# Two-layer trunk: x1's first half turned by way of DRAM, mixing products moved into layer 0, out-projection by halves

**Profiler page.** The page is one execution under the profiler, slowest core; times in us unless marked ns, Lnnn a source line. Parts: engine busy times, 40 slices in busy tenths (PEclk is TensorE's granted clock), DMA queues, the critical chain, the costliest instruction groups (busy, mean ns, idle before and its releaser), DMA issues.

```text
span 410.6 us, 5548 instructions
## 1 busy us (share of the span) xinstructions
PE 406.3 (99%) x2058; PEld 347.2 (85%) x2058; DVE 306.4 (75%) x406; ACT 237.6 (58%) x429; POOL 34.0 (8%) x45
## 2 busy tenths in 40 slices
PE   8999999999999999999999999999999999999996
PEld 8989889898888888888888888888888888888885
DVE  2979996978998856666836989569896699955622
ACT  4845553433735635677737797477875779646310
POOL 0167000000000000121000310010100200000000
PEclk9999999999999999999999999999999999999999
DMA  7996769765469975368895598995989879890002
GB/s 254 387 356 216 255 227 322 283 206 204 134 239 334 329 215 183 104 204 222 283 315 185 176 292 263 314 295 170 285 253 314 281 229 293 276 323 1 2 0 102
DMA packets 57610, 95.70 MB, mean 233 GB/s; under 512 B 9968, under 2 KB 19568, under 8 KB 57584
## 3 DMA queue, kind: packets, MB, share of 16 engines
q1 hardware_dynamic: 56720, 94.29, 72.1%
q10 hardware_dynamic: 864, 1.07, 0.8%
HBM read 84.07 MB, written 11.27 MB: 232 GB/s over the span
## 4 chain that ended last, share of the span: by engine, by line
PE 99%; DVE 0%; issue 0%
PE acc L744 26%; PE acc L746 26%; PE acc L745 26%; PE acc L767 3%; PE acc L789 3%; PE acc L788 3%; PE acc L786 3%; PE aux L879 2%; PE acc L808 1%; PE aux L744 1%; PE aux L745 1%; PE aux L746 1%; PE aux L897 1%; PE aux L898 1%; PE aux L896 1%; PE aux L878 1%
## 5 line engine op out<-in xcount | busy, mean ns | idle before, releaser
L956 DVE TENSOR_TENSOR w_lo<-raw,w_hi 128x2048 fp32r<-128x2048 f32 x65 | 147.9, 2281 | 25.5 <-ACT w_hi L474 25.5
L474 ACT ACTIVATE w_hi<-raw 128x2048 fp32r<-128x2048 f32 x64 | 121.9, 1912 | 46.1 <-PE acc L746 25.1
L744 PE MATMUL acc<-w_hi,hT_hi 128*128 128x512 f32 x320 | 127.9, 400 | 0.0
L746 PE MATMUL acc<-w_hi,hT_lo 128*128 128x512 f32 x320 | 124.8, 390 | 0.0
L745 PE MATMUL acc<-w_lo,hT_hi 128*128 128x512 f32 x320 | 124.6, 389 | 0.0
L746 PEld LDWEIGHTS acc<-w_hi,hT_lo 128*128 128x128 f32 x320 | 60.1, 188 | 12.9
L745 PEld LDWEIGHTS acc<-w_lo,hT_hi 128*128 128x128 f32 x320 | 60.2, 188 | 12.0
L744 PEld LDWEIGHTS acc<-w_hi,hT_hi 128*128 128x128 f32 x320 | 60.2, 188 | 11.8
L744 PE MATMUL acc<-w_hi,aT_hi 128*128 128x512 f32 x144 | 57.0, 396 | 0.0
L746 PE MATMUL acc<-w_hi,aT_lo 128*128 128x512 f32 x144 | 56.1, 390 | 0.0
L745 PE MATMUL acc<-w_lo,aT_hi 128*128 128x512 f32 x144 | 56.1, 389 | 0.0
(11 more groups left out here) (139 smaller groups left out, 478.6 us busy)
## 6 DMA issues: line engine op xcount, KB each, us to landing
raw<-in_w_in_dram SPq DMA_DIRECT2D x46, 1024.0 KB, 7.2
raw<-in_w_out_dram SPq DMA_DIRECT2D x16, 1024.0 KB, 5.8
raw<-in_w_pool_dram SPq DMA_DIRECT2D x4, 1024.0 KB, 8.2
wide<-between SPq DMA_DIRECT2D x32, 128.0 KB, 5.7
between<-wide SPq DMA_DIRECT2D x8, 512.0 KB, 2.8
p_between<-p_blocks SPq DMA_DIRECT2D x12, 192.0 KB, 4.3
p_blocks<-p_between SPq DMA_DIRECT2D x48, 48.0 KB, 2.6
raw<-in_w_in_dram SPq DMA_DIRECT2D x8, 256.0 KB, 6.6
```

Source lines behind the costliest of these rows:

```text
L474: act.activation(w_hi[:, slot, :], raw[:, slot, :], ACT.Copy).then_inc(hi_made, 1)
L744: pe.matmul(a, shi, whi, start=first and k == 0, stop=False)
L746: ins = pe.matmul(a, slo, whi, start=False, stop=last and k == GK - 1)
L956: dve.tensor_tensor(w_lo[:, slot, :], raw[:, slot, :], w_hi[:, slot, :].bitcast(F32), ALU.subtract).then_inc(w_split, 1)
```

**Timings so far.**

| | before |
|---|---|
| median of three runs | 412.37 us |
| the profiled execution, time | 412.54 us |
| its span | 410.6 us |
| TensorE matmul busy | 406.3 us, 99% |
| VectorE busy | 306.4 us, 75% |
| ScalarE busy | 237.6 us, 58% |
| DMA, share of 16 engines | 72.1% in the main queue |
| longest wait of TensorE on another engine | 1.0 us |
| start to start of two w_hi conversions, each released by TensorE (114.67 and 120.11) | 5.44 us |
| second tile of u, group 3, evacuated by VectorE, released by TensorE | from 92.83 us |
| y0_lo of the last quarter on VectorE | 140.59 to 142.78 us |

**Task.**

```python
def pool_layer(x, norm_g, w_in, w_pool, pool_scale, w_out):
    h = rms_norm(x, norm_g)
    u, z = jnp.split(h @ w_in, 2, axis=-1)
    y = pool_mixer(u, w_pool, pool_scale) * jax.nn.silu(z)   # per group: mixed = pooled @ w_pool[g]
    return x + y @ w_out                                     # this is x1, 256 x 1024

def moba_layer(x, norm_g, w_in, q_norm, k_norm, w_out):
    h = rms_norm(x, norm_g)                                  # needs x1, transposed for TensorE
    q, k, v, z = jnp.split(h @ w_in, 4, axis=-1)
...
    return x + (o * jax.nn.silu(z)) @ w_out
```

**Change tried.** Mixing products 1 and 2 go into groups 2 and 3, between u and z, and product 3 directly behind z of group 3. The out-projection computes half 0 completely and then half 1. The first half of x1 is transposed in 32x32 blocks by VectorE, stored to DRAM and fetched; the second half is still transposed by TensorE. The transfer of x into xs moves from behind the fetch of y0's quarter 0 to behind that of quarter 2. Conversions of y0 move to other places in the order of ScalarE and VectorE. The diff, cut to its core:

```diff
-OUT0_ORDER = [(0, 0), (1, 0), (0, 1), (1, 1), (0, 2), (0, 3), (1, 2), (1, 3)]
+OUT0_ORDER = [(half, q) for half in range(2) for q in range(GROUPS)]
-LAYER0.insert(LAYER0.index(("z", 1, 0)), ("mix", 0, 0))
-LAYER0 += [("mix", g, 0) for g in range(1, GROUPS)]
+for g in range(1, GROUPS):
+    LAYER0.insert(LAYER0.index(("z", g, 0)), ("mix", g - 1, 0))
+LAYER0 += [("mix", GROUPS - 1, 0)]
-MIX_BANKS = (2, 0, 1, 3)
+MIX_BANKS = (2, 3, 2, 3)
...
                     if n == LAST_OF["mix", g] + 7:
                         store_y0(g)
-                    if n == LAST_OF["mix", g] + 8:
+                    if n == LAST_OF["mix", g] + (8 if g < GROUPS - 1 else 7):
                         fetch_y0(g)
-                        if g == 0:
+                        if g == 2:
                             sp.dma_start(xs[:, :, :], x[0].rearrange("(t p) n -> p t n", p=P)).then_inc(x_landed, 16)
+            def store_x1():
+                sp.wait_ge(x1_blocked, TT)
+                store_blocks(between[3 + GROUPS], x1_blocks, x1_stored)
+            def fetch_x1():
+                sp.wait_ge(x1_stored, 16)
+                fetch_blocks(qkT[:, 0].rearrange("p h s -> p (h s)"), between[3 + GROUPS], x1T_landed)
...
+                if i == 3:
+                    store_x1()
+                if i == 4:
+                    fetch_x1()
...
 # ScalarE
+                if g == GROUPS - 1:
+                    y0_hi(0)
                 static_hi(GRANULE["u", g, 0] + 4)
...
+                if g == GROUPS - 1:
+                    y0_hi(1)
                 for t in range(TT):
                     layer0_ready(act, t, "z", g)
...
+            def h1_hi():
+                act.wait_ge(x1T_landed, MOVED)
+                for f in range(HPG):
+                    ins = act.activation(hT_hi[:, f, :].rearrange("p (t a i) -> p t a i", t=TT, i=Q), x1T[:, :, f],
+                                         ACT.Copy, scale=gains[:, KD + f:KD + f + 1])
...
+            y0_hi(2)
+            for n in range(LAST_OF["z", GROUPS - 1] + 5, N_L1 + 3):
+                if n == N_OUT0 + 5:
+                    y0_hi(3)
+                if n == N_L1 + 1:
+                    h1_hi()
+                static_hi(n)
+                if n == N_L1:
+                    x1_squares(0)
...
 # TensorE
-                if g == 1:
-                    mix(0, None)
+                if g > 0:
+                    mix(g - 1, (y0_made, 1) if g == 3 else None)
...
-            for g in range(1, GROUPS):
-                mix(g, ((u_made, TT * GROUPS), (gate_made, TT * GROUPS), None, None)[MIX_BANKS[g]])
+            mix(GROUPS - 1, (y0_made, 2))
...
                 pe.wait_ge(y_split, 2 * (q + 1))
-                granule(n, n % RING, half, (y0_made, MIX_BANKS.index(half) + 1), aT_hi, aT_lo, GK * q, first=q == 0,
-                        last=q == 3)
-                if (half, q) == (1, 2):
-                    turn_x1(0)
+                granule(n, n % RING, half, ((u_made, TT * GROUPS), (gate_made, TT * GROUPS))[half], aT_hi, aT_lo, GK * q,
+                        first=q == 0, last=q == 3)
...
 # VectorE
+                if g == GROUPS - 1:
+                    y0_lo(0)
                 n = GRANULE["u", g, 0] + 4
                 weight_lo(n, n % RING)
...
+                if g == GROUPS - 1:
+                    y0_lo(1)
                 n = GRANULE["z", g, 1] + 4
                 weight_lo(n, n % RING)
...
+            def x1_turn():
+                for t in range(TT):
+                    dve.wait_ge(x1_made, t + 1)
+                    dve.transpose(x1_blocks.rearrange("p (b t h i) -> p t h b i", b=P // Q, t=TT, i=Q)[:, t],
+                                  xs[:, t, 0:COLS].rearrange("p (h b i) -> p h b i", b=P // Q, i=Q)).then_inc(x1_blocked, 1)
...
+            y0_out(GROUPS - 1)
+            for n in range(LAST_OF["mix", GROUPS - 1] + 4, N_L1 + 3):
+                if n == N_OUT0 + 4:
+                    y0_lo(2)
+                if n == N_OUT0 + 5:
+                    y0_lo(3)
+                if n == N_OUT0 + 7:
                     x1(0)
+                    x1_turn()
+                if n == N_L1 + 1:
+                    h1_lo()
                 weight_lo(n, n % RING)
```

More of the change, by code:

```diff
@@ L210, in bass_hybrid_trunk @@
         x1_made = sem("x1_made")
+        x1_blocked, x1_stored, x1T_landed = sem("x1_blocked"), sem("x1_stored"), sem("x1T_landed")
         qkv_out = [sem("q_out"), sem("k_out"), sem("v_out")]
@@ L225, in bass_hybrid_trunk @@
         dve_chain, pool_chain = sem("dve_chain"), sem("pool_chain")
-        between = [nc.dram_tensor(f"between{i}", (P, TT * COLS), F32, kind="Internal").ap() for i in range(3 + GROUPS)]
+        between = [nc.dram_tensor(f"between{i}", (P, TT * COLS), F32, kind="Internal").ap() for i in range(3 + GROUPS + 1)]
         p_between = [nc.dram_tensor(f"p_between{h}", (P, 3 * P), F32, kind="Internal").ap() for h in range(HPG)]
         block = ctx.enter_context(nc.Block())
-        y0_blocks = [buf.rearrange("p a b -> p (a b)")[:, 0:TT * COLS] for buf in
-                     (xs[:, :, :], qkT[:, 0], qkT[:, 1], ysb[:, 0])]
+        xs_halves = [xs[:, :, :].rearrange("p t n -> p (t n)")[:, i * TT * COLS:(i + 1) * TT * COLS] for i in range(2)]
+        y0_blocks = [xs_halves[0], xs_halves[1], xs_halves[0], ysb[:, 0].rearrange("p t n -> p (t n)")]
+        x1_blocks = y1_blocks
+        x1T = qkT[:, 0].rearrange("p h s -> p (h s)").rearrange("p (a t h i) -> p t h a i", a=P // Q, t=TT, h=HPG)
         y0T = [quarters[:, g].rearrange("p t n -> p (t n)").rearrange("p (a t h i) -> p t h a i", a=P // Q, t=TT, h=HPG)
@@ L522, in pooled_out, with y0_hi @@
                 act.activation(aT_hi[:, HPG * g:HPG * (g + 1), :], pooled, ACT.Copy).then_inc(pooled_hi, 1)
+            def y0_hi(g):
+                act.wait_ge(y0T_landed, MOVED * (g + 1))
+                for h in range(HPG):
+                    f = HPG * g + h
+                    ins = act.activation(aT_hi[:, f, :].rearrange("p (t a i) -> p t a i", t=TT, i=Q), y0T[g][:, :, h],
+                                         ACT.Copy, scale=gains[:, 2 * KD + f:2 * KD + f + 1])
+                    if h % 2:
+                        ins.then_inc(y_hi, 1)
             def layer0(g):
@@ L545, in _, with x1_squares @@
                 layer0(g)
[L547 to L558, removed]
-                for g in range(1, GROUPS):
-                    if n == LAST_OF["mix", g] + (7 if g > 1 else 6):
-                        y0_hi(g)
-            def h1_hi(half):
+            def h1_hi():
[3 more added lines that the diff above has]
+                                         ACT.Copy, scale=gains[:, KD + f:KD + f + 1])
+                    if f % 2:
+                        ins.then_inc(h_hi, 1)
+            def x1_squares(half):
                 for t in range(TT):
@@ L696, in layer1 @@
                 tanh_z(g, not attend)
-            h1_hi(1)
+            x1_squares(1)
+            for b in range(2):
+                turned_hi(hT_hi, HPG + 2 * b, 2 + b, (h_turned, b + 1), h_hi, gain=KD)
             act.wait_ge(rstd_made, 2)
@@ L1048, in y0_out @@
                 dve.wait_ge(y0_made, g + 1)
+                if g == 2:
+                    dve.wait_ge(y0_stored, 16)
                 blocks(y0_blocks[g], quarters[:, g]).then_inc(y0_blocked, 1)
@@ L1097, in _ @@
                 layer0(g)
[L1099 to L1105, removed]
             def x1(half):
@@ L1114, in x1, with h1_lo @@
                     ins.then_inc(x1_made, 1)
[L1116 to L1122, removed]
+            def x1_turn():
[3 more added lines that the diff above has]
+                                  xs[:, t, 0:COLS].rearrange("p (h b i) -> p h b i", b=P // Q, i=Q)).then_inc(x1_blocked, 1)
+            def h1_lo():
+                for f in range(HPG):
+                    if f % 2 == 0:
+                        dve.wait_ge(h_hi, f // 2 + 1)
+                    for t in range(TT):
+                        tile = slice(t * P, (t + 1) * P)
+                        ins = dve.scalar_tensor_tensor(hT_lo[:, f, tile].rearrange("p (a i) -> p a i", i=Q), x1T[:, t, f],
+                                                       gains[:, KD + f:KD + f + 1],
+                                                       hT_hi[:, f, tile].bitcast(F32).rearrange("p (a i) -> p a i", i=Q),
+                                                       ALU.mult, ALU.subtract)
+                    if f % 2:
+                        ins.then_inc(h_split, 1)
+            y0_out(GROUPS - 1)
[5 more added lines that the diff above has]
+                if n == N_OUT0 + 7:
                     x1(0)
+                    x1_turn()
+                if n == N_L1 + 1:
+                    h1_lo()
                 weight_lo(n, n % RING)
[L1125 to L1128, removed]
             x1(1)
@@ L1248, in layer1 @@
                 gate_z(g)
-            h1_lo(1)
+            for b in range(2):
```

(1 more changed line is left out.)

**Outcome.** The kernel now needs 1.0% more time.

The changed kernel takes 416.6 us (median of six runs, 414.95 to 418.62), against 412.43 us before (412.31 to 413.78, six runs). The ratio is 1.010, with a 95% interval of 1.0083 to 1.0117. The change costs 4.2 us. The forecast was 413.6 us.

What follows compares the result with a forecast made beforehand. The prediction took TensorE, busy 99% of the span, to bound the kernel: 412.4 us less 1.0 for the removed transposes plus 2.2 for two overlapping waits gives 413.6 us, 8 times in 10 between 411.5 and 415.2.

Steps and rivals of the forecast that it cites:

- TensorE bounds the kernel: Whole kernel: TensorE is busy 99% of the span, so only work taken from it or waits put in its way move the end.
- The eight transposes of x1's first half give back 1.0 us: TensorE, x1's first half: removing eight transposes saves 0.87 us, counted as 1.0 us with the pipe's restart.
- Mixing product 3 waits 0.5 us for aT_lo: Last mixing product, group 3: aT_lo comes 16.85 us after u, TensorE after 16.3 us, so it waits 0.5 us.
- The two waits overlap to 2.2 us: Layer 0: the aT_lo wait and the wait for y0's last quarter (ready 138.4, TensorE there 136.2) cost 2.2 us in all.
- The sum, +1.2 us: Whole kernel: 412.4 us less 1.0 for the transposes plus 2.2 for the waits gives 413.6 us.
- A wait costs its own length: TensorE's two waits: entered in the sum as 2.2 us together; a pipe restart was counted only around the removed transposes.
- Later steps have slack: After the two waits: nothing added; x1's first half has some 20 us from its sum to layer 1.
- The other side, a store and fetch under 3 us each: y0's last quarter: with nothing ahead in the queue, the second wait vanishes; 411.7 us, or 411.4 with no wait.

**Why the prediction was wrong.**

**The main cause.** The kernel got slower because TensorE, which never waited in the middle of the kernel before, now waits 2.2 us at the fourth out-projection block for the last quarter of y0. The change needs that quarter two blocks sooner, and it put x's 1 MB into the DMA queue ahead of the quarter's store. With that one load moved behind the quarter's fetch the wait was gone and the time fell from 416.6 to 413.4 us: 3.2 of the 4.2 us. In a part of the runs a second loss follows, a granted clock of half for 3 us. With the wait filled with ten matmuls whose product nobody uses, none of six runs had a low clock, and the kernel took 415.1 us.

The forecast was 413.6 us, 3.0 too low. In the profiled execution, where the clock did not fall, 0.9 us of that are in layer 0 and 2.0 in layer 1, for which the sum had nothing.

Point by point:

- *TensorE bounds the kernel, so only its own work and waits count.* Right: in the profiled execution the 4.1 us of longer span are all found as distances between its matmuls.
- *The eight transposes of x1's first half give back 1.0 us.* Nearly right on TensorE: 0.89 us, 0.79 by the gap and 0.10 by the restart; from mixing product 3 to the turn of x1's second half it was 52.71 us with the transposes put back, against 51.82. In the time of the whole kernel it did not show: with x loaded later in both kernels, 413.2 us with the transposes on TensorE and 413.4 by way of DRAM.
- *Mixing product 3 waits 0.5 us for aT_lo, as VectorE now evacuates and transposes mixing product 2 ahead of it.* Right: 0.55 us, and 0.14 us of restart that the sum did not have.
- *The two waits overlap to 2.2 us, as the last quarter is ready at 138.4 us and TensorE would be there at 136.2.* The mechanism was right, sizes were off. The operand was ready at 138.96, and VectorE's transpose was done at 125.16, as forecast. The forecast saw x's 1 MB in the queue and gave the store 0.1 us more for it than the 4.6 us before. The store took 6.5 us, not 4.7; the fetch until ScalarE 4.2, not 4.7; the conversions 3.1, not 3.5. The queue was full (DMA share 1.02) from 117 to 130 us: from 113.7 on, three weight blocks of 1 MB, a fetch of 0.5 MB and 1 MB of x went into it ahead of the store. With x alone taken out from ahead of it, the store took 3.95 us. With both restarts the waits cost 3.0 us, not 2.2.
- *The sum, +1.2 us.* Layer 0 measured +2.1 us. That alone would have given about 414.5 us, inside the stated range of 411.5 to 415.2.
- *A wait costs its own length.* This failed: the sum had no term for what follows a pause, neither the restarts (0.14 us each) nor the clock. In the changed kernel and the one that only uses another DRAM buffer, six of ten runs had a mean clock of 0.995 or 0.996 and took 417.8 us on average; the other four took 415.9 us. In a profile of the latter, TensorE stood still for 2.39 us between two starts, where 0.23 is normal, and then ran at a granted clock of 0.50, which is 1.2 GHz, from 139 to 142 us: from 138.62 to 142.37 us it started nine matmuls, where 2.2 us would do with the usual restart. That is 1.6 us. A low clock (0.995 or 0.996) came in eight of the fourteen runs of the three kernels with such a pause, in none of the thirty-four runs of the four other variants, and in one of forty runs of the kernel before (0.995, 416.48 us), which has no such pause in its profile. So the pause makes it likely, and it is not shown to be the only thing that brings it.
- *Later steps have slack.* This failed too, and in the profiled execution it is the larger miss. The forecast looked at x1's first half alone, and there it held: its operands were split by 161.4 us, five before layer 1 starts. In layer 1's attention it did not. The probabilities also go through DRAM, and in the profiled execution they arrived late: TensorE waited for them twice, 1.1 us by the profile, and fell behind by 1.0 and 0.65 us at these two places and by 0.3 us at a third, so the layer took 2.0 us more than before. The issues of the probabilities' stores and fetches match those before to within 0.8 us, shifted by 2.0, until one store took 6.2 us in the place of 3.8; from then on they are up to 2.8 us later than the shift. That store was issued at 290.9 us, behind the fetch that feeds the first of the two waits, so it is no cause of it: this fetch, last issued at 290.4, landed 6.6 us later, and its operand had had a slack of 1.3 us before. Why these transfers took longer stays open.
- *The other side, a store and fetch under 3 us each.* Did not happen: the quickest store of the last quarter in any of these profiles took 3.95 us, and the fetch 4.2. The longer wait could go all the same, because each being near 4 us was enough.

The Trainium skill, page "TensorE: Matmul & The Clock Gate", section "Part 1: The HAM clock gate", says that the array's clock is gated by how busy the engine has lately been, with 1.2 GHz for the idle state and 2.4 GHz for the busy one. By that rule a pause can cost time after it has ended, and the traces with a granted clock of 0.50 behind a pause of 2.2 and of 2.4 us agree, as does the one where the pause was filled, without such a stretch. In the profiled execution of the changed kernel itself the clock stayed at 1.00 after a pause of 2.4 us, so the same wait does not always bring it.

The Trainium skill, page "DMA: Bandwidth & Descriptors", section "Queues, rings and completion order", says that each DMA engine consumes the descriptors of one ring in order. That agrees with the store that took 6.5 us behind x's load and 3.95 us without it.

**What stays open.** With the long wait gone the medians are still 0.7 to 0.8 us above the one before (with x alone moved the interval, ratios of 0.9992 to 1.0033, takes in no difference; with the transposes put back, 1.0012 to 1.0031, it does not), where the sum for layer 0 with x alone moved is negative (0.7 us of wait less 0.9 for the transposes). Layer 1 took 0.4 to 2.0 us longer than in the profile before in all five kernels with x1's trip through DRAM, and 0.0 to 0.4 in the three without; single profiles are too few to say that the trip does this, and no mechanism was found. The loss comes some 128 us or more behind the mark, nearly always at a wait for the probabilities, and 0.4 us of it also in the kernel before with one more tensor, so it does not need the trip or the pause. That later probabilities are the cause of the longer layer 1 was read from the waits and not tested by a run. Why a store can take 5.5 us with x behind it, as it did when aT_lo was made earlier, is open too. That the additional DRAM tensor shifts addresses was tested, and is not the cause: the kernel before took 412.63 us with it.

**What to carry to other kernels.**

When a product is moved ahead, write down for each operand when it is ready and when it is wanted, by the queue it travels in: a store or fetch takes its own time plus what was put into the queue in front of it, and a large load that nobody needs yet belongs behind the small transfer that somebody waits for. In a kernel whose TensorE never stops, a saving of 0.9 us is not worth a pause of 2 us, and behind such a pause the clock may cost another 1.6 us, in some runs and not in others; look at the clock of every run and not only at the median. Repairing one wait lets TensorE arrive earlier at the next one, so the slack behind it has to be counted again: when the shorter wait, at mixing product 3, was repaired, TensorE stood still at the fourth out-projection block again and the time rose from 413.4 to 415.0 us.

**What the runs showed of the hardware that was not expected.**

- A pause of TensorE of 2.2 to 2.4 us, counted from start to start, was followed in two of three profiled executions by about 3 us at a granted clock of 0.50 (matmuls of 128x512 0.43 us apart, not 0.227). In the third, with the longest pause of the three (2.42 us), the clock stayed at 1.00.
- In the kernel with aT_lo made earlier the clock did not fall at once: 1.1 us after the restart TensorE still ran at full rate, and only then at half.
- A store of 0.5 MB took 3.95 us from issue to landing, and 6.5 us when 1 MB of x had gone into the queue ahead of it, with the DMA share at 1.02 over the 13 us from 117 on.
- Eight transposes of 128x128 in a row cost a busy TensorE 0.89 us together, 0.11 each, though each is shown 0.27 us long.
